# A hybrid decoder block with a top-2 mixture of experts: token rows scattered to expert order by indirect stores, the first expert's rows picked by matrix multiplication

## Chip, cores and metric

The kernel runs on one core of a Trainium2 chip. The metric is the device time of one execution in microseconds (us); lower is better. The engines are PE (matrix multiplication, with PEld for its weight loads), DVE (vector), ACT (scalar functions), POOL (GpSimd) and SP, which here only issues DMAs. They run side by side and wait for one another through semaphores.

## What is computed

One layer on 512 tokens of width 1024, then a final RMSNorm. Cut to what matters here:

```python
mod = silu(c) @ w_ada + b_ada                      # six rows of 1024: sh1, sc1, g1, sh2, sc2, g2
h  = rmsnorm(x, norm1_g) * (1 + sc1) + sh1
x  = x + g1 * (mix(h @ w_in) @ w_out)              # mix: gated short convolution and causal pooling
h2 = rmsnorm(x, norm2_g) * (1 + sc2) + sh2
s  = sigmoid(h2 @ w_router)                        # 16 experts in 4 groups
best group by its two largest (s + bias); the two best experts of that group, weights s normalised
for e in range(16):
    y   = (silu(h2 @ gate[e]) * (h2 @ up[e])) @ down[e]
    out = out + combine[:, e] * y
x = rmsnorm(x + g2 * out, final_g)
```

## The kernel before

Everything is fp32, held as high and low parts: each product of the large matrix multiplications is three passes (high by high, high by low, low by high). ACT makes the high part of a weight tile, DVE (or POOL for the left operands before the experts) the low part, PE multiplies. Tokens are 4 tiles of 128 rows (t = 0 to 3); a width of 1024 is 8 slices of 128 (k) or two halves of 512 (h). PSUM has eight banks. Weights stream by SP's queue into `ring`, six slots of 2 MB.

The program is one instruction list per engine, written out by hand; the order in each list and the semaphore waits set the order of the work. Its stages:

1. adaLN rows: DVE accumulates w_ada slices (`ada`, L776) between other work; PE spreads a row over partitions with a matrix of ones (`spread`, L1290).
2. Input projection, 16 output tiles (`tiles`, L187), then output projection: 8 tiles (n = 16 to 23 in the code's counter NP + h*4 + t; h is the half of the columns). After each, DVE adds the gated result to `x_sb` (`residual`, L887). Between these, PE transposes the new rows and multiplies by the router (`x2_by_channel`, `logits`), ACT sums squares (`square`, L633) and DVE writes the normalised rows `h2` (`norm2_rows`, L909). `between` (L1340) places, among others, sixteen one-column matmuls at L1347 that turn the rows of scale and shift into columns.
3. Selection: DVE ranks the scores (`ranks`, L1002) to the mask of chosen experts (L1032), PE counts ranks (L1401), and DVE builds for each expert a one-hot matrix of its token slots (`token_numbers`, L1040). PE multiplies these by token numbers (`numbers`, L1501), DVE copies the result out as row indices (`read_numbers`, L1050). POOL has stored h2 to DRAM (`store_h2`, L430) and gathers 128 rows for an expert by its indices (`gather`, L453). This is done in six batches of experts, the last three while the first experts run. `warm` (L1413) issues matmuls whose results are not used.
4. Experts 0 to 15: PE transposes the gathered rows (`sel`), ACT and DVE split them (`sel_copy`, `tokens_low`), PE does gate and up (48 matmuls), then the down product of the expert before (24), then transposes of the hidden rows. POOL stores the rows of expert e-2 to `y_rows` and gathers rows for e+2.
5. Tail: `place_slots` (L1109) finds where each token's two expert rows lie in `y_rows`; POOL gathers them (`rows_of`, L473), DVE adds them, then the final norm and the stores. Tokens beyond 128 for one expert go to overflow chunks behind row 2048; with these inputs that branch is not taken.

## Time and profile before

| | |
|---|---|
| Median of 3 runs (range) | 573.36 us (572.08 to 575.05) |
| Profiled execution: its time, its span | 571.41 us, 569.8 us |
| PE, DVE, ACT, POOL busy in the span | 476.9, 473.4, 312.2, 128.2 us |
| Mean granted TensorE clock | 0.932 of full |
| DMA | 167.40 MB, mean 294 GB/s |

The profiled execution is one run; its span goes from the first to the last instruction, and 1.6 us of its time lie around the span. Busy sums do not show which engine bounds which stage; the chain of waits and the timelines do.

### The profile page before, as it was taken

The numbers are of one execution on the slowest core, as the hardware profiler recorded it, in microseconds if no ns is written. First come the engines' busy times: TensorE is split into PE (matmuls) and PEld (weight loads), VectorE is DVE, ScalarE is ACT, GpSimd is POOL, SyncE is SP. The second block draws the span as 40 slices with busy tenths as digits, with TensorE's granted clock in tenths as the row PEclk, the third lists the DMA queues.
The fourth block names the chain that finished last, engine by engine and source line by source line (L and its number), as shares of the span: only waits on it lengthen the run. The fifth ranks groups of instructions, "written<-read, shape, count | busy, mean of one in ns | idle before, by whom it ended". The sixth has DMA issues, their size and how long they took to land.

```text
span 569.8 us, 6514 instructions
## 1 busy us (share of the span) xinstructions
PE 476.9 (84%) x2293; PEld 386.8 (68%) x2293; DVE 473.4 (83%) x486; ACT 312.2 (55%) x415; POOL 128.2 (23%) x123
## 2 busy tenths in 40 slices
PE   0447999999899991778999999999999999999600
PEld 0436777777688871566878888888888888888500
DVE  0786588997849878669999999999999999998756
ACT  3434233232434533328767887778877778776202
POOL 3022445656335420200201012110120101000140
PEclk9966999999989995698999999999999999999855
DMA  8999633756931229666999999999999999945284
GB/s 269 411 393 391 226 142 118 258 216 209 377 151 37 113 78 364 221 191 238 375 360 382 384 415 411 412 412 412 411 412 412 412 412 409 411 167 185 77 314 163
DMA packets 47510, 167.40 MB, mean 294 GB/s; under 512 B 3552, under 2 KB 4096, under 8 KB 47488
## 3 DMA queue, kind: packets, MB, share of 16 engines
q1 hardware_dynamic: 39104, 143.15, 65.6%
q0 software_dynamic: 6384, 22.57, 10.5%
q10 hardware_dynamic: 2000, 1.38, 0.9%
q8 instruction: 13, 0.21, 0.2%
q14 instruction: 9, 0.07, 0.0%
HBM read 154.52 MB, written 12.58 MB: 293 GB/s over the span
## 4 chain that ended last, share of the span: by engine, by line
PE 69%; DVE 18%; issue 3%; ACT 3%; DMA 3%; POOL 2%; SPq 0%; DVEq 0%; POOLq 0%; ACTq 0%
PE bank L1453 42%; PE bank L1307 12%; PE bank L1387 6%; DVE acc L787 4%; DVE ring_low L878 2%; PE bank L1409 2%; POOL low L438 2%; DMA x_sb<-in_x_dram 2%; PE bank L1294 2%; DVE yT L1046 1%; DMA ring<-y_rows,slot_main 1%; PE bank L1476 1%; DVE ring L1244 1%; ACT yT L638 1%; PE bank L1438 1%
## 5 line engine op out<-in xcount | busy, mean ns | idle before, releaser
L1453 PE MATMUL bank<-ring_low,high 128*128 128x512 f32 x368 | 115.7, 394 | 0.0
L878 DVE TENSOR_TENSOR ring_low<-ring,low 128x2048 fp32r<-128x2048 f32 x48 | 108.2, 2282 | 1.2 <-ACT low L623 1.2
L878 DVE TENSOR_TENSOR ring_low<-ring,high 128x2048 fp32r<-128x2048 f32 x48 | 108.3, 2281 | 0.0
L623 ACT ACTIVATE high<-ring 128x1024 fp32r<-128x1024 f32 x96 | 97.2, 1057 | 8.9 <-PE bank L1453 6.6
L623 ACT ACTIVATE low<-ring 128x1024 fp32r<-128x1024 f32 x96 | 97.0, 1057 | 6.2 <-PE bank L1453 6.0
L1453 PEld LDWEIGHTS bank<-ring_low,high 128*128 128x128 f32 x368 | 69.8, 190 | 15.2
L787 DVE SCALAR_TENSOR_TENSOR acc<-ring,c_act,acc 128x1024 f32<-128x1024 f32 x48 | 74.7, 1556 | 4.1
L1453 PE MATMUL bank<-low,high 128*128 128x512 f32 x184 | 59.4, 400 | 3.7 <-DVE low L1143 3.1
L1453 PE MATMUL bank<-high 128*128 128x512 f32 x184 | 59.1, 403 | 2.8 <-DVE low L1088 2.1
L438 POOL TENSOR_TENSOR low<-ring,high 128x512 fp32r<-128x512 f32 x32 | 49.2, 1537 | 49.1 <-ACT high L543 49.0
L1453 PE MATMUL bank<-low 128*128 128x512 f32 x184 | 58.1, 393 | 0.0
L1307 PE MATMUL bank<-high 128*128 128x512 f32 x128 | 54.3, 424 | 4.2 <-DVE low L810 2.8
L1453 PE MATMUL bank<-high,low 128*128 128x512 f32 x184 | 57.2, 392 | 0.0
L543 ACT ACTIVATE high<-ring 128x512 fp32r<-128x512 f32 x32 | 20.2, 631 | 66.5 <-PE bank L1307 60.1
L1307 PE MATMUL bank<-low,high 128*128 128x512 f32 x128 | 50.9, 397 | 0.0
L1307 PE MATMUL bank<-high,low 128*128 128x512 f32 x128 | 50.8, 396 | 0.0
L1453 PEld LDWEIGHTS bank<-low,high 128*128 128x128 f32 x184 | 33.9, 191 | 10.5 <-DVE acc L1107 3.3
L1453 PEld LDWEIGHTS bank<-high 128*128 128x128 f32 x184 | 33.8, 191 | 9.5 <-DVE low L1088 2.3
L1453 PEld LDWEIGHTS bank<-low 128*128 128x128 f32 x184 | 34.9, 190 | 7.6
L1453 PEld LDWEIGHTS bank<-high,low 128*128 128x128 f32 x184 | 34.8, 189 | 7.6
L459 POOL DMA_DIRECT2D y_rows<-acc x15 | 8.6, 574 | 137.0 <-DVE acc L1107 137.0
L438 POOL TENSOR_TENSOR low<-yT,high 128x512 fp32r<-128x512 f32 x16 | 26.8, 1678 | 33.8 <-ACT high L543 33.8
(197 smaller groups left out, 705.4 us busy)
## 6 DMA issues: line engine op xcount, KB each, us to landing
ring<-in_w_gate_up_dram SPq DMA_DIRECT2D x32, 2048.0 KB, 11.2
ring<-in_w_down_dram SPq DMA_DIRECT2D x16, 2048.0 KB, 11.7
ring<-in_w_ada_dram SPq DMA_DIRECT2D x8, 2048.0 KB, 10.9
ring<-in_w_ada_dram SPq DMA_DIRECT2D x8, 1024.0 KB, 17.8
ring<-in_w_in_dram SPq DMA_DIRECT2D x8, 1024.0 KB, 15.2
y_rows<-acc POOLq DMA_DIRECT2D x15, 512.0 KB, 7.0
ring<-in_w_out_dram SPq DMA_DIRECT2D x2, 2048.0 KB, 8.1
x_sb<-in_x_dram SPq DMA_DIRECT2D x4, 512.0 KB, 9.2
```

The lines of the kernel that those rows point to most:

```text
L438: nc.gpsimd.tensor_tensor(wsplit[1][:, b % 2], lhs_half(b), as_f32(wsplit[0][:, b % 2]), ALU.subtract).then_inc(lhs_low, 1)
L459: pool.dma_start(y_dram[e * P:(e + 1) * P, :], y_sb[e % 2]).then_inc(stored[e % 2], 16)
L543: nc.scalar.activation(wsplit[0][:, b % 2], lhs_half(b), ACT.Copy).then_inc(lhs_high, 1)
L623: nc.scalar.activation(to, ring_k[slot_of(kind, e, odd, k // 4)][:, k % 4, :], ACT.Copy).then_inc(piece_high, 1)
L638: nc.scalar.activation(squares[:, 0:4, :], x_sb[:, t, h * HALF:(h + 1) * HALF].rearrange("p (k j) -> p k j", k=4), ACT.Square, accum_out=s ...
L787: V.scalar_tensor_tensor(out=acc[:, j % 2, :], in0=ring_k[ADA_SLOTS[j][k // 4]][:, k % 4, :], scalar=c_act[:, k:k + 1], in1=acc[:, j % 2, ...
L878: V.tensor_tensor(two(low_k[slot][:, k:k + 2, :]), two(ring_k[slot][:, k:k + 2, :]), as_f32(pair_high[at]), ALU.subtract).then_inc(pair_lo ...
L1294: last = mm(bank[b + h][:], ones[:], acc[:, j % 2, h * HALF:(h + 1) * HALF], start=True, stop=True)
L1307: last = mm(bank[n % 4][:], wsplit[w][:, b % 2, k % 4, :], hT[h][:, k, :], start=k == 0 and q == 0, stop=k == KD - 1 and q == 2)
L1387: last = mm(bank[n % 4][:], wsplit[r][:, b % 2, i % 4, :], (wout_high, wout_low)[w](h, i), start=i == 0 and q == 0, stop=i == KD - 1 and q ...
L1409: last = nc.tensor.transpose(bank[5 + k // 4][:, (k % 4) * P:(k % 4 + 1) * P], xg[i][:, k * P:(k + 1) * P], ident[:])
L1453: last = mm(bank[to + h][:], left[a][:, k, :], w[:, h * HALF:(h + 1) * HALF], start=k == 0 and q == 0, stop=k == (KD if kind == GU else KF ...
```

## The change

Token rows go the other way. `token_slots` (a part of the former `place_slots` and `weights`) runs right after the ranks and gives each token its two places; POOL stores each tile of h2 twice with those places as row indices, straight into `y_rows`, and waits for all eight stores. Rows for experts 1 to 15 are then plain loads of 128 consecutive rows. Expert 0's rows are picked by PE: 32 fp32 matmuls of the h2 tiles with one one-hot matrix (`first_hot`). The one-hot matrices of the other experts, the token-number matmuls and the idle matmuls (`WARM = 0`) go.

What comes with it: h2 lives in ring slot 1, so the weight load for that slot waits for the scatter. All of `y_rows` (2944 rows, 12.06 MB) is first filled from `x_sb` by six DMAs on SP's queue during the input projection, and DVE waits for them (`filled`) ahead of the first residual. The rows of scale and shift become columns by a round trip through DRAM (`mod_rows`) and one transpose, in place of the sixteen matmuls. The squares of the first half, the remaining `ada` steps, the `spread` of the last gate and several splits move to earlier places; `residual(1, 1)` and `(1, 2)` move ahead of the norm work of a tile before. `combine` weights are made after expert 2, `final_slots` (the rest of `place_slots`) after expert 3.

```diff
 @block.sync
+            for t in range(NT):
+                sp.wait_ge(x_in[t], 16)
             for j in range(2, 5):
...
                     ada(j, half, ADA_SLOTS[j][half], [ada2_in[n]], 4)
+                    if half:
+                        for i in (2 * (j - 2), 2 * (j - 2) + 1):
+                            n = min(NT, (MAIN + MOST_OVER * P - i * T) // P)
+                            sp.dma_start(y_dram[i * T:i * T + n * P, :].rearrange("(t p) d -> p t d", p=P),
+                                         x_sb[:, 0:n, :]).then_inc(filled, 16)
...
-            gate_up(0, 1, 5)
             ada(5, 0, 0, [ada2_in[6]], 4)
             ada(5, 1, 1, [ada2_in[7]], 4)
+            gate_up(0, 1, 5)
+            sp.wait_ge(scale_ok, 2)
+            sp.wait_ge(bc_ev, 4)
+            for j, row in enumerate((scale2_bc, shift2_bc)):
+                sp.dma_start(mod_dram[j:j + 1, :], row[0:1, :]).then_inc(prm_in, 16)
+            sp.wait_ge(prmT_pe, 1)
+            sp.wait_ge(prm_in, 96)
+            for j in range(2):
+                sp.dma_start(prm[j * KD:(j + 1) * KD, :],
+                             mod_dram[j:j + 1, :].rearrange("a (k p) -> (a k) p", p=P)).then_inc(prm_in, 16)
             sp.wait_ge(ada_ok, 44)
             gate_up(1, 0, 0)
...
-            sp.wait_ge(ada_ok, 48)
+            sp.wait_ge(scattered, 32 * NT)
+            sp.wait_ge(sel_pe, 1)
             gate_up(1, 1, 1)
             sp.wait_ge(piece_pe, 4)
-            for i in range(2):
-                sp.wait_ge(gathered[i], 16)
             gate_up(2, 1, 4)
 @block.gpsimd
+            pool.wait_ge(slots_ok, 1)
+            pool.wait_ge(filled, 16 * 6)
             for t in range(NT):
-                pool.wait_ge(h2_stored[t], 16)
+                pool.wait_ge(h2_ok, 2 * t + 2)
+                for i in range(2):
+                    pool.indirect_dma_start(out=y_dram[:, :],
+                                            out_offset=bass.IndirectOffsetOnAxis(ap=slot_u[:, i, t:t + 1], axis=0),
+                                            in_=h2[t], in_offset=None).then_inc(scattered, 16)
+            pool.wait_ge(scattered, 32 * NT)
+
+            def fetch(e):
+                pool.dma_start(xg[e % 2], y_dram[e * P:(e + 1) * P, :]).then_inc(gathered[e % 2], 16)
...
-            pool.wait_ge(slots_ok, 1)
+            pool.wait_ge(slots_ok, 2)
 @block.vector
             split_out_low(0)
+            ada_next(4)
+            dve.wait_ge(filled, 16 * 6)
             residual(0, 0)
-            ada_next(2)
+            split_out_low(1, 0, 3)
...
+            norm2_rows(3, 1)
             dve.wait_ge(rank_pe, 1)
...
+            V.tensor_tensor(first_hot, q.to_broadcast([P, NT, P]), iota_1[:].unsqueeze(1).to_broadcast([P, NT, P]),
+                            ALU.is_equal).then_inc(hot_ok, 1)
...
+            token_slots()
+            split_low(GU, 0, False, range(1, 2))
...
             tokens_low(0)
-            weights()
-            token_numbers(3)
             expert(0, False)
-            read_numbers(3)
-            token_numbers(4)
             expert(1, True)
...
             expert(2, False)
-            read_numbers(5)
+            weights()
             expert(3, True)
+            final_slots()
...
             hidden_low(E - 1)
-            place_slots()
 @block.scalar
-            act.wait_ge(idx_ok, len(BATCHES))
+            act.wait_ge(sel_pe, 1)
             act.dma_start(final_bc, final_g.rearrange("(a d) -> a d", a=1).to_broadcast([P, D])).then_inc(final_in, 16)
 @block.tensor
                 if (n, i) == (NP + 1, 3):
+                    pe.wait_ge(prm_in, 128)
                     pe.wait_ge(scale_ok, 2)
-                    pe.wait_ge(bc_ev, 4)
-                    for j, row in enumerate((scale2_bc, shift2_bc)):
-                        for k in range(KD):
-                            last = mm(bank[7][:, j * KD + k:j * KD + k + 1], row[:, k * P:(k + 1) * P], ident[:, 0:1],
-                                      start=True, stop=True)
-                    last.then_inc(chan_pe, 1)
+                    nc.tensor.transpose(bank[7][:, 0:2 * KD], prm[0:2 * KD, :], ident[0:2 * KD, 0:2 * KD]).then_inc(chan_pe, 1)
...
             def first_rows():
-                pe.wait_ge(gathered[0], 16)
+                pe.wait_ge(hot_ok, 1)
                 for k in range(KD):
-                    last = nc.tensor.transpose(bank[5 + k // 4][:, (k % 4) * P:(k % 4 + 1) * P],
-                                               xg[0][:, k * P:(k + 1) * P], ident[:])
+                    for t in range(NT):
+                        last = mm(bank[5 + k // 4][:, (k % 4) * P:(k % 4 + 1) * P], h2[t][:, k * P:(k + 1) * P],
+                                  first_hot[:, t, :], start=k % 4 == 0 and t == 0, stop=k % 4 == 3 and t == NT - 1)
```

PE in the selection, before, from the rank counts (`mask`, in `mixbuf`, by `ones_h`) to the first expert's matmuls; `tok_id` marks the token-number matmuls, `high` by `high` the idle ones, `scale_bc` the gathered rows:

```order
L1401 MATMUL bank<-mixbuf,ones_h 128x16 x4
L1507 MATMUL bank<-tok_id,yT 128x1 x8
L1417 MATMUL bank<-high 128x512 x4
L1507 MATMUL bank<-tok_id,yT 128x1 x8
L1294 MATMUL bank<-acc,ones 128x512 x2
L1507 MATMUL bank<-tok_id,yT 128x1 x16
L1417 MATMUL bank<-high 128x512 x8
L1423 MATMUL bank<-ident,scale_bc 128x128 x8
```

The same place of the changed kernel, from the last router product on (`ring` holds the h2 tiles, `yT` the one-hot matrix):

```order
L1303 MATMUL bank<-wr,acc 128x16 x4
L1252 MATMUL bank<-acc,ones 128x512 x2
L1367 MATMUL bank<-mixbuf,before 128x16
L1367 MATMUL bank<-mixbuf,ones_h 128x16
L1367 MATMUL bank<-mixbuf,before 128x16
L1367 MATMUL bank<-mixbuf,ones_h 128x16 x2
L1367 MATMUL bank<-mixbuf,before 128x16
L1367 MATMUL bank<-mixbuf,ones_h 128x16 x3
L1367 MATMUL bank<-mixbuf,before 128x16
L1367 MATMUL bank<-mixbuf,ones_h 128x16 x4
L1384 MATMUL bank<-yT,ring 128x128 x32
L1399 MATMUL bank<-high 128x512 x2
```

The spread of the last gate moved ahead of the counts, and between the counts and the experts 32 products of 128 columns stand in place of token numbers, idle matmuls and transposes.

POOL's DMAs from the selection on, before (`h_rows` is h2 in DRAM; `scale_bc` and `shift_bc` are the two row buffers):

```order
L432 DMA h_rows<-mixbuf 128x1024 x2
L432 DMA h_rows<-work 128x1024
L432 DMA h_rows<-mixbuf 128x1024
L454 DMA scale_bc<-h_rows,idx_main 128x1024
L454 DMA shift_bc<-h_rows,idx_main 128x1024
```

And in the changed kernel (`ring` again holds h2):

```order
L449 DMA y_rows<-ring,slot_u 2944x1024 x8
L455 DMA shift_bc<-y_rows 128x1024
L455 DMA scale_bc<-y_rows 128x1024
L455 DMA shift_bc<-y_rows 128x1024
L455 DMA scale_bc<-y_rows 128x1024
L459 DMA y_rows<-acc 128x1024
```

Four plain stores and a gather for each expert became eight indexed stores, all ahead of the first plain load.

SP's queue ahead of the experts, changed kernel; the fills, the two small round-trip pairs and the last weight loads before the expert loop:

```order
L272 DMA ring<-in_w_ada_dram 128x4x1024 x2
L310 DMA y_rows<-x_sb 128x4x1024
L310 DMA y_rows<-x_sb 128x3x1024
L314 DMA ring<-in_w_out_dram 128x4x1024 x2
L318 DMA ring<-in_w_gate_up_dram 128x4x1024
L272 DMA ring<-in_w_ada_dram 128x4x1024 x2
L318 DMA ring<-in_w_gate_up_dram 128x4x1024
L333 DMA mod_rows<-scale_bc 1x1024
L333 DMA mod_rows<-shift_bc 1x1024
L337 DMA prm<-mod_rows 8x128 x2
```

None of the `y_rows` and `mod_rows` transfers stood there before; the second gate_up load moved behind the last two w_ada loads.

## Rows read from the trace of the kernel before

**Rows 1.** Stretches: length, busy PE, PEld, DVE, ACT, POOL, clock, DMA share, GB/s.
```profile
60.00:130.00 70.00, 69.09 (x287) 53.01 (x285) 58.59 (x50) 21.31 (x36) 37.75 (x27) 1.00 0.50 180
158.00:162.00 4.00, 4.00 (x26) 3.53 (x25) 3.85 (x4) 2.70 (x5) 1.85 (x2) 1.00 0.99 395
162.00:166.00 4.00, 4.00 (x27) 3.62 (x27) 0.36 (x1) 0.00 (x0) 1.48 (x1) 0.88 0.03 10
...
424.00:442.00 18.00, 18.00 (x87) 14.96 (x87) 17.22 (x13) 14.13 (x17) 1.54 (x2) 1.00 1.03 412
549.00:556.00 7.00, 0.00 (x0) 0.00 (x0) 3.66 (x3) 1.38 (x3) 2.55 (x3) 0.50 0.83 285
```
**Rows 2.** Chain of waits, two experts of the loop: start, length, engine, tile, line.
```profile
424.10 10.93 PE bank L1453 x48
...
441.83 10.93 PE bank L1453 x48
```
**Rows 3.** Chain of waits in the output projection.
```profile
160.70 3.46 PE bank L1347 x32
164.16 12.84 PE bank L1387 x48
...
212.97 0.69 DVE x_sb L894
```
**Rows 4.** Timeline of ACT: start, length, line, operation; idle time before, its releaser.
```profile
208.58 0.63 ACT L638 ACTIVATE yT<-x_sb 128x512 f32<-128x512 f32 x1 [4.87 <-DVE x_sb L894]
```
**Rows 5.** Chain of waits from the selection to expert 3.
```profile
220.73 0.23 DVE yT L990
...
225.51 0.24 DVE mixbuf L1032
...
233.01 3.78 PE bank L1294 x4
...
239.10 0.45 PE bank L1423 x4
...
244.15 2.36 DVE yT L1046 x2
...
253.10 1.84 PE bank L1443 x8
...
258.49 1.20 DVE low L1088 x2
...
300.01 5.02 PE bank L1453 x22
```
**Rows 6.** Timeline of PE: the first transposes of the program.
```profile
22.41 6.67 PE L1269 MATMUL bank<-ident,yT 128*128 128x128 f32 x32 [16.73 <-ACT yT L531]
```
**Rows 7.** Timeline of DVE: one half-tile of h2, and first and last step of the slots.
```profile
219.34 0.74 DVE L911 SCALAR_TENSOR_TENSOR mixbuf<-x_sb,stat,scale_bc 128x512 f32<-128x512 f32 x1
...
532.46 0.17 DVE L1112 TENSOR_SCALAR mixbuf<-mixbuf 128x16 f32<-128x16 f32 x1
...
535.95 0.17 DVE L1130 CAST slot_u<-mixbuf 128x8 uint32<-128x8 f32 x1
```
**Rows 8.** POOL's indexed loads: duration min/median/max; two issues; time to landing of L476.
```profile
L454 POOL DMA_INDIRECT scale_bc<-h_rows,idx_main x8: 936/988/2764, 229.1 to 453.9; - x8
...
547.14 1.01 POOL L476 DMA_INDIRECT ring<-y_rows,slot_main x1 [3.24 <-DMA y_rows<-acc]
548.46 1.22 POOL L476 DMA_INDIRECT ring<-y_rows,slot_main x1 [0.31 <-issue]
...
DMA to landing us min/median/max: 4.4/5.8/7.7
```
**Rows 9.** DMA issues: KB each, median us from issue to landing.
```profile
out_dram<-ring SPq DMA_DIRECT2D x8, 256.0 KB, 2.1
```
**Rows 10.** Timelines of SP's and ACT's DMA issues in the tail.
```profile
538.06 3.03 SPq L361 DMA_DIRECT2D y_rows<-acc  x2
...
538.25 0.35 ACTq L739 DMA_DIRECT2D yT<-in_final_g_dram  x1
```

301 lines of the change are left out of this document (109 added, 192 removed).

## Prediction, made before the changed kernel ran

> **What bounds the kernel now.** I read the stretches first. In the expert loop [rows 1] PE is busy for all 18.00 us of 18, DVE for 17.22, and the DMA engines show a share of 1.03 at 412 GB/s: three resources near their limit at once. The chain of waits names the one that counts. Two experts of the loop [rows 2] begin 17.73 us apart and the chain runs through PE's matmuls, 10.93 us for the 48 of gate and up; the other 6.8 us are 24 down matmuls and two sets of transposes, also PE's. So from expert 3 on, where the chain shows a start at 300.01 us [rows 5], an expert costs 17.73 us and only PE work could change that. The change leaves PE's work there as it is. A gain must come from the way to that point or from the tail.
>
> On the way, the chain shows the selection as a row of hand-overs [rows 5]: first ranking step at 220.73, mask at 225.75, spread of the last gate at 233.01, picked rows transposed at 239.10, one-hot work on DVE at 244.15, end of expert 0's gate_up at 254.94, first low part for expert 1 at 258.49. PE is a guest there. In the tail POOL waited 3.24 us for a store of expert rows to land before its last four loads at 547.14 [rows 8].
>
> **Output projection.** At 160.70 the sixteen one-column matmuls take 3.46 us, and the 48 matmuls behind them 12.84 us [rows 3] where 48 take 10.93 at the full clock [rows 2]: the granted clock was 0.88 in that stretch [rows 1], so 1.9 us went to the lower level, 1.2 GHz. The change removes the 3.46 and puts in a wait for a round trip through DRAM. SP issues the write behind four 2 MB weight loads, and the queue runs at 395 GB/s until 162 us and at 10 after [rows 1]. If the write has to wait for that, it starts at 162.1; two small transfers follow each other with an issue of about 0.4 between. The nearest row is 2.1 us for 256 KB [rows 9], so the columns are there at 166.7 at the latest, and at 160.7, without a stall, if the write is not held at all. I take 166.3, near the upper end, since the loads are issued first: PE then idles 5.6 us; after 0.1 for the transpose the 12 matmuls left of that tile take a quarter of 10.93 and the same 1.9 for a low clock, 4.6. PE comes out at 171.0 where it came out at 168.8: +2.2 us.
>
> The Trainium skill, "DMA: Bandwidth & Descriptors", section on the anatomy of one DMA, gives about 2.0 us as the fixed cost of a transfer of any size. By it the columns would come at 162.1 + 2 × 2.0 + 0.4 = 166.5, inside the bounds; no row here shows a 4 KB transfer on SP's queue alone.
>
> Behind it, ACT held the splits for PE back behind squares that wait for DVE, 4.87 us at the last one [rows 4]; the new order issues the splits first. From 171.0 PE has six tiles of 24 matmuls at 5.47 (half of [rows 2]), 7 sets of four transposes at 0.45 [rows 5] and 6 of eight small products at 0.86 [rows 3], 41.1 us: 212.1. The last root of ACT then stands behind a PSUM copy that waits for PE, so DVE gets to the last residual about 1.2 us later; with its 1.4 us it ends at 214.7, against 213.66 [rows 3]: +1.0 us. The six fills of `y_rows` (12.06 MB, 29 us at 412 GB/s) go where the DMA share is 0.50 over 70 us [rows 1]; I cost them at nothing. Without that cover a late w_ada load would hold DVE and, through it, the tiles: up to 5 us.
>
> **Selection.** From the last residual to the first ranking step passed 7.07 us, and 5.02 to the mask [rows 3, 5]; both contain the same work after the change, so the mask comes at 226.8. Then a half-tile of h2 (1.39 us [rows 7]) moved behind the mask, one small step (0.24) and the one-hot matrix for expert 0 (0.6, half of one of the two in the 2.36 us row [rows 5]): 229.05. The 32 fp32 products are 64 instructions. The nearest row is the transposes of the same shape: 0.208 us each at the start of the program [rows 6], 0.11 at 239.10 [rows 5]. PE comes from a pause at the low clock. In the selection before, the clock was back at its full level soon after 3.78 us of dense matmuls [rows 5]; I take 4 us low (19 instructions) and 45 at 0.11: 9.0 us, bounds 7.0 and 13.3. They end at 238.1, and gate_up of expert 0 runs without its stall on DVE, since the one-hot work and weights are out of its way: 249.0, against 254.94.
>
> That is not yet the gain, because expert 1 needs the scatter. DVE's slots take 3.66 us (first to last step [rows 7]) and six more small steps at 0.24: 234.2. Then eight indexed stores. None is in the trace; an indexed load of the same 512 KB is. POOL can issue one every 1.32 us (547.14 to 548.46), the first lands after 4.4 [rows 8], and four of them held the DMA engines for 7 us, 1.75 each [rows 1]. So the last lands at 234.3 + 4.4 + 7 × 1.75 = 251.0; by POOL's issue alone it would be 247.9. I take 251.0, as stores and loads move the same bytes. Behind it on POOL stands the load of expert 1's rows, and on SP the weights for slot 1, 4.2 MB more and a down load, with which it shares the engines: 5.5 us (between 4.4 and 7.7, median 5.8 [rows 8]): 256.7. PE has been idle since 249.0, so the eight transposes cost 1.7; a copy and the first subtraction 0.6 each (half of 258.49's 1.20 [rows 5]): gate_up of expert 1 starts at 259.6, against 259.1. PE's 5.9 us are spent waiting for the scatter.
>
> If DVE's one-hot work still stood between, expert 1 would go as before: 40.9 us from 259.1 to 300.01 [rows 5]. It is gone, and with it the token-number matmuls of PE; of the weights seven small steps stay, behind expert 2, where DVE has caught up. So expert 1 takes 10.93 + 1.9 for a low clock + 6.8 and expert 2 17.73: expert 3 starts at 296.8. That is **−3.2 us** on the way to the loop.
>
> **Tail.** `place_slots` left DVE, but PE's last matmuls end no sooner, so the last rows are stored as before (issues from 538.06 [rows 10]). What changes is what that store shares the engines with: two of the indexed loads and the 512 KB load of `final_g` (issued at 538.25 [rows 10]) go out before it. A 256 KB store alone lands in 2.1 [rows 9], so it is down when POOL has issued its fourth load, and the wait of 3.24 [rows 8] goes: **−3.0 us**, bounds 0 and −3.24.
>
> **Sum.** 571.41 − 3.2 − 3.0 = 565.2 us against the profiled execution. The median of the runs is 1.95 above that execution, so I put the median at **567.2 us**, −1.1%. Less than about 0.5% (2.9 us) cannot be told from no change here.
>
> **Rivals.**
> *A, the scatter is the slow step.* Each microsecond it lands after 251.0 is a microsecond lost. At 257 the whole gain is gone, at 260 the kernel is slower by 0.5%. For it: one of the indexed loads took 2.76 us on POOL instead of 0.96 [rows 8]; with eight in a row each at 2.76 + 0.31 the last lands at 234.3 + 7 × 3.07 + 4.4 = 260.2, and the time is 576.4. Against it: the median is 0.99, and DVE has few instructions to run in that stretch. The Trainium skill, "SBUF — State Buffer", section "Who interferes with whom", has a DVE instruction with two SBUF inputs block a POOL instruction that reads SBUF; the low parts of the weights are such instructions, and the loop, where they fill DVE, shows POOL's median unharmed.
> *B, the scatter runs at POOL's issue rate.* 247.9 instead of 251.0: 564.1.
> *C, the early stage pays.* A late load behind the fills, or a longer round trip: +5, 572.2. Against it: the share of 0.50.
> *D, the loop gives it back.* With a DMA share of 1.03 [rows 1], a PE that comes earlier may find its weights late; then only the tail is left, 570.4. Against it: the chain in the loop shows no DMA.
> A clock that stays low through the 32 products is no rival: 13.3 us and a slow start end expert 0 at about 255, still before 256.7.
>
> **How the numbers follow.** Forecast 0.42 (564 to 570 by its own bounds), A 0.22, B 0.18, C 0.10, D 0.08. From 562.5 (B with the whole of the tail's bound) to 576 (A nearly in full) no more than 2 in 10 is left out. Faster by over 0.5% means under 570.5: the forecast, B and half of D, with a little off for errors in the tail, 0.64. Within 0.5%: half of A, half of C, the rest of D, 0.20. Slower: the rest, 0.16.
>
> **What would show it.** PE idle before the one transpose near 160 to 166; last residual near 214.7; the 32 products starting near 229 and taking 9 us; the last scatter landing near 251 and PE idle before expert 1's transposes; expert 3 at 296.8; experts 17.73 apart; POOL's last four loads from about 544. I am wrong if the stores take much more or less than 1.75 each, if DVE rather than the rows is what expert 1 waits for, or if POOL still waits for the last store.

## The result, and the profile after

The changed kernel takes 570.97 us (median of 18 runs, 569.62 to 573.36), the kernel before, on the same chip, 573.66 (18 runs, 570.66 to 575.05). The ratio is 0.9960, 95% interval 0.9946 to 0.9975: faster by 2.7 us, 0.4%, just under the bound of 0.5% that the prediction set. Forecast were 567.2 us and −6.2. The direction held and the time lies in the range; the size is less than half of what was forecast.

The profiled execution of the changed kernel took 571.73 us with a span of 570.1, against 571.41 and 569.8 before. One pair of executions thus shows no gain at all, where the medians show 2.7 us. Further profiles of both kernels (below) say why.

The chain of waits of the changed kernel, in order of time: start, length, engine, tile, line.

```profile
149.13 14.22 DMA mod_rows<-shift_bc
...
165.37 12.91 PE bank L1351 x48
...
213.21 0.70 DVE x_sb L892
...
217.71 3.62 PE bank L1252 x4
...
221.84 0.59 ACT gate_bc L674
...
227.73 0.67 DVE ring L909
...
229.28 0.69 DVE yT L1031
...
248.58 4.08 DMA y_rows<-ring,slot_u
...
252.94 8.02 DMA shift_bc<-y_rows
261.01 1.99 PE bank L1375 x8
...
283.95 10.95 PE bank L1414 x48
...
313.31 0.87 PE bank L1375 x8
...
507.94 0.87 PE bank L1375 x8
```

Read it from the last residual, which ends at 213.91 (213.21 + 0.70), 0.25 us later than before [rows 3]. Then come the selection, the scatter, whose last store lands at 252.66, and 8.02 us for the fetch of expert 1's rows: that is the longest step on the way to expert 1's first matmul, and PE idles through it. At 313.31 PE does the transposes for expert 4, and from there to 507.94, eleven experts on, the chain is PE's alone, 17.69 us an expert.

The timeline of the same kernel, instructions of four engines put in order of time, with the idle time ahead of each and what ended it:

```profile
165.14 0.23 PE L1313 MATMUL bank<-ident,prm 16*128 16x16 f32 x1 [3.62 <-DMA prm<-mod_rows]
...
222.71 0.23 DVE L980 TENSOR_TENSOR yT<-mixbuf,bias_bc 128x64 f32<-128x64 f32 x1 [1.65 <-ACT mixbuf L676]
...
230.03 9.12 PE L1384 MATMUL bank<-yT,ring 128*128 128x128 f32 x64 [1.68 <-DVE yT L1031]
...
234.75 2.29 DVE L876 TENSOR_TENSOR ring_low<-ring,high 128x2048 fp32r<-128x2048 f32 x1
...
235.14 2.81 POOL L449 DMA_INDIRECT y_rows<-ring,slot_u  x1 [29.81 <-DVE slot_u L1061]
238.25 0.98 POOL L449 DMA_INDIRECT y_rows<-ring,slot_u  x1 [0.30 <-issue]
...
240.80 2.74 POOL L449 DMA_INDIRECT y_rows<-ring,slot_u  x1 [0.30 <-issue]
...
261.01 1.97 PE L1375 MATMUL bank<-ident,shift_bc 128*128 128x128 f32 x8 [10.94 <-DMA shift_bc<-y_rows]
...
547.18 1.22 POOL L473 DMA_INDIRECT ring<-y_rows,slot_main  x1 [1.89 <-DMA y_rows<-acc]
```

The fp32 products took 9.12 us, forecast 9.0. DVE waits 1.65 us for the sigmoid of the router scores, which was not foreseen: on ACT it stands behind the two copies of the last gate, and these wait for PE's spread, 3.62 us at the low clock. Three of POOL's eight scatter instructions take 1.9 to 2.8 us. PE waits 10.94 us for the rows, forecast 7.7 (249.0 to 256.7). In the tail POOL's wait is 1.89, where 3.24 stood [rows 8] and none was forecast.

The stretches around the selection (length, busy PE, PEld, DVE, ACT, POOL, clock, DMA share, GB/s):

```profile
215.00:230.00 15.00, 6.06 (x27) 3.34 (x26) 12.49 (x38) 8.67 (x13) 0.00 (x0) 0.50 0.58 235
230.00:250.00 20.00, 19.97 (x112) 17.79 (x112) 12.04 (x26) 5.10 (x6) 12.27 (x8) 0.91 0.44 174
250.00:300.00 50.00, 37.52 (x173) 30.61 (x173) 37.30 (x27) 32.33 (x39) 3.27 (x6) 0.90 0.98 378
```

The DMA engines are half empty up to 250 and full from there: the scatter's end releases 6 MB of weights and two fetches at once. Here lies the largest error of the forecast.

### The profile page after: what moved, and what is told of

Same layout as the page of the kernel before. It is cut to its first block, busy times and chain, and to the rows that moved or that the text cites. A ratio compares the mean times of both kernels' runs of the same rounds, so it can differ in the third digit from the quotient of the medians.

```text
span 570.1 us, 6272 instructions
## 1 busy us (share of the span) xinstructions
PE 473.1 (83%) x2178; PEld 386.0 (68%) x2178; DVE 462.7 (81%) x471; ACT 311.5 (55%) x415; POOL 123.1 (22%) x124
## 4 chain that ended last, share of the span: by engine, by line
PE 66%; DVE 14%; DMA 8%; POOL 4%; issue 3%; ACT 3%; SPq 1%; POOLq 0%; DVEq 0%; ACTq 0%
PE bank L1414 41%; PE bank L1265 11%; PE bank L1351 7%; DVE acc L785 4%; DMA mod_rows<-shift_bc 2%; PE bank L1375 2%; DVE ring_low L876 2%; POOL y_rows L449 2%; DMA x_sb<-in_x_dram 2%; POOL low L437 2%; DMA shift_bc<-y_rows 1%; PE bank L1252 1%; PE bank L1303 1%; DMA ring<-y_rows,slot_main 1%; PE bank L1437 1%
## 5 line engine op out<-in xcount | busy, mean ns | idle before, releaser
L785 DVE SCALAR_TENSOR_TENSOR acc<-ring,c_act,acc 128x1024 f32<-128x1024 f32 x48 | 76.9, 1603 | 4.3
L537 ACT ACTIVATE high<-ring 128x512 fp32r<-128x512 f32 x32 | 20.2, 631 | 66.8 <-PE bank L1265 60.2
L1414 PEld LDWEIGHTS bank<-high 128*128 128x128 f32 x184 | 33.4, 188 | 8.3 <-DVE ring_low L876 1.4
L1265 PEld LDWEIGHTS bank<-high 128*128 128x128 f32 x128 | 24.6, 192 | 13.3 <-issue 6.0
```

Of the source, the lines that this page charges most:

```text
L537: nc.scalar.activation(wsplit[0][:, b % 2], lhs_half(b), ACT.Copy).then_inc(lhs_high, 1)
L785: V.scalar_tensor_tensor(out=acc[:, j % 2, :], in0=ring_k[ADA_SLOTS[j][k // 4]][:, k % 4, :], scalar=c_act[:, k:k + 1], in1=acc[:, j % 2, ...
L1265: last = mm(bank[n % 4][:], wsplit[w][:, b % 2, k % 4, :], hT[h][:, k, :], start=k == 0 and q == 0, stop=k == KD - 1 and q == 2)
L1414: last = mm(bank[to + h][:], left[a][:, k, :], w[:, h * HALF:(h + 1) * HALF], start=k == 0 and q == 0, stop=k == (KD if kind == GU else KF ...
```

## The experiments

Each was timed beside the kernel before on the same chip. All results (each of the two kernels was timed twice more in this way); "way" is the time from the end of the last residual to expert 4's transposes in the one profiled execution. The edits below are shown shortened; in them gate_up(e, half) loads 2 MB of expert e's gate and up weights, down(e) its 2 MB of down weights, and fetch(e) its rows. A "2 MB load" is one of the first two.

| run | edit to the changed kernel | median us | ratio to before, 95% interval | way, us |
|---|---|---|---|---|
| after_again | none | 570.46 | 0.9955 (0.9933 to 0.9977) | 99.2 |
| after_third | none | 570.56 | 0.9962 (0.9945 to 0.9979) | 98.9 |
| before_again | the kernel before, unedited | 573.50 | 1.0006 (0.9989 to 1.0023) | 98.9 |
| before_third | the kernel before, unedited | 573.11 | 0.9993 (0.9975 to 1.0010) | 101.0 |
| rows_first | weights wait for the rows | 571.51 | 0.9974 (0.9954 to 0.9994) | 98.3 |
| staged | transfers one after the other | 571.16 | 0.9954 (0.9937 to 0.9971) | 99.2 |
| rows_staged | both | 571.52 | 0.9960 (0.9940 to 0.9980) | 99.5 |
| score_first | sigmoid ahead of copies | 569.67 | 0.9943 (0.9922 to 0.9963) | 98.9 |
| early_work | DVE's work into its wait | 569.57 | 0.9917 (0.9890 to 0.9945) | 98.0 |
| idle_matmuls | 52 idle matmuls | 569.17 | 0.9929 (0.9902 to 0.9955) | 97.3 |
| one_input | DVE's low parts, one input | 569.00 | 0.9911 (0.9893 to 0.9928) | 97.0 |
| front_best | rows_staged, score_first, early_work | 570.13 | 0.9944 (0.9924 to 0.9965) | 97.4 |
| pick_two | expert 1 picked by PE too | 574.59 | 1.0034 (1.0015 to 1.0053) | 103.9 |
| h2_slot3 | h2 in another ring slot | 570.59 | 0.9961 (0.9942 to 0.9979) | 99.2 |
| slot3_rows | that, and weights and expert 2's rows wait for the rows | 565.64 | 0.9868 (0.9847 to 0.9890) | 96.1 |
| slot3_best | that, score_first, early_work | 564.75 | 0.9847 (0.9821 to 0.9872) | 95.5 |
| slot3_sooner | that, 2 MB beside the scatter | 570.66 | 0.9943 (0.9922 to 0.9964) | 98.9 |
| final_late | final_g loaded as before | 571.62 | 0.9958 (0.9942 to 0.9975) | 99.5 |

My theory after the first result was that the rows of expert 1, not PE's work, set the way to the loop, because their fetch shares the engines with weights released at the same moment. Rivals: a fetch behind a scatter is slow by itself; the clock; DVE; the sum of the bytes; and that nothing is lost there, the profiles being chance.

### Both kernels again: where the 2.7 us lie

> The changed kernel once more, unedited, for a second profile. The first pair of profiles showed expert 3's place in the chain 2.4 us later than before and the spans equal, while the medians of 18 runs differ by 2.7 us. If the profiles only fell on different sides of their runs' spread, this one comes within 1 us of 570.97 us, the rows of expert 1 land again near 261 and the ratio to before is 0.995 to 0.997. If the front of the program is what varies, the landing of the last scatter or of the rows moves by more than 1 us between the two profiles.

> The changed kernel unedited, a third profile, and the one that the three runs beside it are compared with. The two profiles so far have expert 4's transposes at 313.31 and 313.40 and the last four loads 4.8 and 4.6 us behind the last expert's output; this one should have 313 to 314.5 and 4.4 to 5.2; ratio to before 0.994 to 0.998.

> The kernel before, unedited, for a second profile. Its first profiled execution, 571.41 us, lay 2.25 us under the median of its runs; the changed kernel's two lay 0.8 over and 1.5 under. If that first profile was a fast one of its kind, this one has a span of 571 to 573 and expert 4's transposes (310.93 in the first) near 312 to 313, as late as in the changed kernel; then the change loses nothing on the way to the loop and the gain of 2.7 us in the medians is the tail's and the loop's. If it is typical, the place is again within 0.5 of 310.9 and the medians contradict the profiles. Ratio to itself 0.998 to 1.002.

> The kernel before, unedited, a third profile, for the breakdown by stretches. From the end of the last residual to expert 4's transposes the two so far took 97.3 and 98.9 us (the changed kernel 99.4, 99.2 and 98.9), from the end of the last expert's output to the end of the span 29.1 and 28.9 (the changed kernel 27.8, 26.9 and 25.5), from expert 4's to expert 15's transposes 195.03 both times (194.63 all three). If these are the kernel's and not one execution's, this one has 97 to 99, 28.5 to 29.5 and 195.0; ratio to itself 0.998 to 1.002.

Each kernel has three profiles. By stretch, in us (last residual's end; way from there to expert 4's transposes; eleven experts to expert 15's; from there to the last expert's output; tail to the end of the span):

| | residual | way | loop | last expert | tail | span |
|---|---|---|---|---|---|---|
| before | 213.66 | 97.27 | 195.03 | 34.75 | 29.09 | 569.8 |
| | 213.78 | 98.92 | 195.03 | 34.56 | 28.91 | 571.2 |
| | 212.87 | 100.99 | 195.04 | 34.66 | 29.15 | 572.7 |
| after | 213.91 | 99.40 | 194.63 | 34.40 | 27.76 | 570.1 |
| | 214.16 | 99.24 | 194.63 | 34.71 | 26.86 | 569.6 |
| | 212.98 | 98.92 | 194.63 | 34.69 | 25.48 | 566.7 |
| mean after − before | +0.2 | +0.1 | −0.4 | −0.1 | −2.35 | −2.4 |

The sum of the stretches, −2.4, agrees with the medians. The way to the loop, forecast at −3.2, gained nothing that three executions of each kernel can show (those of before differ by 3.7 us among themselves); the tail gave 2.35 of a forecast 3.0; the loop was 0.4 shorter, which nobody forecast. The expected 313 to 314.5 missed in after_third (311.90) because its residual came 1 us sooner; its way was as long. Its last four loads began 3.4 us behind the last expert's output, not 4.4 to 5.2. Of before, the second profile came as expected, and the third left the expected 97 to 99: the first profile, on which the whole prediction rests, had the shortest way of the three. In its chain, against the chain and PE's timeline of the third profile:

```profile
267.17 5.70 PE bank L1453 x24
...
310.93 0.88 PE bank L1409 x8
```
```profile
268.49 7.33 PE bank L1453 x24
...
313.86 0.88 PE bank L1409 x8
```
```profile
268.49 0.70 PE L1453 MATMUL bank<-low,high 128*128 128x512 f32 x2 [2.23 <-DVE ring_low L878]
...
269.73 1.05 PE L1453 MATMUL bank<-low 128*128 128x512 f32 x2
```

The same 24 matmuls took 5.70 us in the one and 7.33 in the other. In the third profile the pairs at 1.05 us, the lower level of the clock, come behind PE's wait for DVE; in the first they came ahead of it (260.64 to 264.05), where that wait hid them. This is 1.6 of the 3.7 us between the two. Against a way of 99.06, before's mean, the same step of the prediction would have promised 5.0 us (3.2 + 1.8).

### The fetch beside weight loads

> One wait is added on SP: the loads of gate_up(1, 1), gate_up(2, 1) and down(1), 6 MB, go out when expert 1's rows have landed, not when the scatter has. Theory (the loads of weights slow the fetch of expert 1's rows): the fetch takes 4.0 to 5.5 us in place of 8.0, the rows land near 257.5, expert 1's gate_up starts near 261 in place of 264.4; the weights come about 4.5 us later, so expert 1's second half or its down product waits for them, and the time is 568 to 573. Rival (a fetch straight behind a scatter takes 8 us whatever else runs): the rows land near 261 again, the weights come 8 us later, and the time is 575 to 579.

```diff
 sp.wait_ge(sel_pe, 1)
+sp.wait_ge(gathered[1], 16)
 gate_up(1, 1, 1)
```

> Of the five transfers that the changed kernel sends off when the scatter has landed, only expert 1's rows and gate_up(1, 1) go out at once; down(1) waits for gate_up(1, 1) to land, gate_up(2, 1) for down(1), and the fetch of expert 2's rows for that of expert 1's. The bytes are the same, 7 MB. Theory (transfers that nobody needs yet slow the two that PE waits for): rows land 5 to 6 us after their issue in place of 8.0, gate_up(1, 1) 6.5 to 8 in place of 13, both ahead of need, expert 1's gate_up starts near 261.5, expert 4's transposes, at 313.4 in the changed kernel, come 2 to 3 us sooner, and the time falls by 1.5 to 3 us to about 568.5. Rival (the sum of the bytes is the bound, whatever their order): down(1) and gate_up(2, 1) land late enough that PE waits for them, and the time stays within 1 us of 570.5.

```diff
 gate_up(1, 1, 1)
-sp.wait_ge(piece_pe, 4)
-gate_up(2, 1, 4)
 sp.wait_ge(piece_pe, 8)
+sp.wait_ge(slot_in[1], 16)
 down(1, 5)
+sp.wait_ge(slot_in[5], 32)
+gate_up(2, 1, 4)
...
 fetch(1)
+pool.wait_ge(gathered[1], 16)
 fetch(2)
```

The chain of rows_first, and that of staged:

```profile
250.82 3.96 DMA shift_bc<-y_rows
254.86 9.02 DMA ring<-in_w_gate_up_dram
```
```profile
251.83 7.94 DMA shift_bc<-y_rows
```

With no weight load beside it the fetch takes 3.96 us (only the fetch of expert 2's rows follows, 0.6 us behind); with one 2 MB load 7.94, as much as with three (8.02, 7.99, 8.23 in the three unedited profiles). So the fetch is slow because of the one load sent off a moment ahead of it, and the half of my theory that blamed the other loads fell, with no gain in the time. The Trainium skill, "DMA: Bandwidth & Descriptors", section "Queues, rings and completion order", has each DMA engine serve its queues in turn, one packet each. By equal turns the fetch would end after 1 MB, an estimate of 3.96 + 1.3 = 5.3 us; the measured 7.9 is longer, and the measurement decides.

But rows 4 us sooner made no faster kernel: in rows_first the chain goes on to gate_up(1, 1), which lands at 263.9 and which PE then waits for, through DVE's low part (2.65 us at 269.46). Both edits together, with gate_up(1, 1) as the only load behind the rows:

> Behind the scatter the transfers go one after the other in the order in which PE needs them: expert 1's rows alone, then gate_up(1, 1), then down(1) with expert 2's rows, then gate_up(2, 1). The two runs before it showed the fetch at 3.96 us with no load beside it and at 7.94 with one 2 MB load beside it, and gate_up(1, 1) at 9.0 us with two more loads beside it. Theory (order is what counts; 7 MB are 17 us of the engines' time in all): rows land 4.0 us behind their issue, near 255.5, gate_up(1, 1) 5.5 us later, near 261.3, expert 1's gate_up starts near 258.8 and its second half waits about 2 us for the weights; expert 4's transposes come 3 to 4 us before 313.4, time 567 to 568. Rival (DVE, not the transfers, sets the stretch): expert 1 starts sooner, PE waits longer for low parts behind it, and the time falls by under 1 us.

```diff
 sp.wait_ge(sel_pe, 1)
+sp.wait_ge(gathered[1], 16)
 gate_up(1, 1, 1)
 (then as in staged, fetch(2) behind slot_in[1])
```

No gain: the rival's time, but not its cause, DVE. The rows landed after 3.62 us, but each of the three loads in a row took 7.7 to 10 us, the last landing at 282.4, and PE waited for it. Loads that wait for one another leave the engines empty between them, 284 GB/s at a DMA share of 0.75 here:

```profile
251.00:283.00 32.00, 23.46 (x100) 18.87 (x101) 21.93 (x15) 17.40 (x21) 2.21 (x4) 0.89 0.75 284
```

against 384 GB/s at 0.99 in the unedited kernel from 253 to 283:

```profile
253.00:283.00 30.00, 20.45 (x91) 16.46 (x92) 18.80 (x14) 18.40 (x22) 2.15 (x4) 0.83 0.99 384
```

### The other suspects one by one

> On ACT the sigmoid of the router scores goes ahead of the two copies of the last gate, which wait for PE's spread at the low clock; the copies are needed only by expert 0's output rows. Theory (every microsecond ahead of the scatter is a microsecond of the time): DVE's first ranking step comes 1.6 us sooner, near 221.1, mask near 226.1, slots near 233.2, expert 1's rows near 259.3, and the time falls by 1.3 to 1.7 us. Rival (the DMA engines or the loop set the end): the mask comes sooner but the time stays within 0.5 us.

```diff
-act.wait_ge(gate2_pe, 1)
-(two copies to gate_bc)
 act.wait_ge(raw_ok, 1)
 nc.scalar.activation(route[0], route[0], ACT.Sigmoid)
+act.wait_ge(gate2_pe, 1)
+(two copies to gate_bc)
```

POOL's first scatter came 19.5 us after the residual in place of 20.9 to 21.2, 1.5 us sooner; the way became 0.3 us shorter, the median 0.8 us (570.46 to 569.67 on the same chip), within the intervals; the theory wanted 1.3 to 1.7. The rest was given back at the scatter and the fetch (8.47).

> Work that does not depend on expert 1's rows is moved into DVE's and ACT's wait for them: the splits and the low part of weights 2 and 3 of gate_up(1, 0) ahead of the copy of the rows, and the seven small steps of the gate weights from behind expert 2. No transfer changes. Theory (in this stretch DVE, which idles 8 to 10 us in the wait for rows and has no gap from there to 305, sets when PE gets on): DVE has 4.1 us less to do behind the rows, the 48 matmuls of expert 1's gate_up take 11 to 12 us in place of 13.9, the transposes at 313.4 come 2.5 to 4 us sooner, time 566.5 to 568. Rival (the weights' transfers set it): DVE and PE wait for gate_up(1, 1), 13 us after 252.7, or the loads behind it, and the time falls by less than 1 us.

```diff
 silu(e)
+split(GU, 1, True, range(2, 4))      # on ACT, ahead of the rows
 sel_copy(e + 1)
...
 split_low(GU, e + 1, not odd, range(1))
+split_low(GU, 1, True, range(1, 2))  # on DVE, ahead of the rows
+weights()
 tokens_low(e + 1)
```

> Idle matmuls are put into PE's two waits: 12 behind the spread of the last gate, 40 behind expert 0's gate_up, up to about 260. Theory (the clock costs only where PE itself is waited for): the 64 product instructions take 7 to 8 us in place of 9.1 and expert 0 ends sooner, which nobody waits for; the eight transposes of expert 1's rows take 0.9 in place of 1.98, and the time falls by 0 to 1.1 us. Rival (leaving the idle matmuls out cost the change its gain): the time falls by 2 us or more.

```diff
-WARM = 0
+WARM = 12
...
 first_gate_up()
+for _ in range(40):
+    mm(bank[7][:], chunk_high[7][:, 0:P], chunk_high[7][:, 0:HALF], start=True, stop=True)
 sel(1, 1, 16)
```

These two belong together. PE's timeline at the start of expert 1, one row of after_again, one of early_work and two of idle_matmuls (pairs of matmuls):

```profile
264.45 1.05 PE L1414 MATMUL bank<-ring_low,high 128*128 128x512 f32 x2
```
```profile
263.32 1.06 PE L1418 MATMUL bank<-ring_low,high 128*128 128x512 f32 x2
```
```profile
263.68 0.62 PE L1414 MATMUL bank<-ring_low,high 128*128 128x512 f32 x2
...
267.09 0.73 PE L1414 MATMUL bank<-high 128*128 128x512 f32 x2 [0.97 <-DVE ring_low L876]
```

After its wait PE runs the first pairs at 1.05 us, the lower level of the clock (1.2 GHz), in place of 0.62. With idle matmuls in the wait the clock stays up, and PE meets DVE's late low part instead (so it does in the changed kernel's first profile, where the clock was up at once and the 48 matmuls took 12.8 us). With DVE's part done early the clock is low and the 48 matmuls still take 13.6 us: neither theory's 11 to 12 nor the weights of its rival. Each stop hides behind the other, and the edits shortened the way by only 1.2 us (early_work) and 1.9 (idle_matmuls; between its theory's 1.1 and its rival's 2). The 12 idle matmuls in the earlier wait did not speed up the products, which took 9.59 us and not the expected 7 to 8. The two edits together were not run, but slot3_best below has both stops gone: DVE's part is early, and the granted clock is 1.00 from 257 to 268, where after_again has 0.50 from 263 to 269.

```profile
257.79 0.62 PE L1419 MATMUL bank<-ring_low,high 128*128 128x512 f32 x2
```

There the 48 matmuls take 11.0 us (257.22 to 268.25), as early_work's theory had it.

> The three low parts of expert 0's gate_up that DVE works out while POOL issues the scatter are made by an instruction with one input in SBUF, a product with a small constant, in place of a subtraction with two; what is left out is the true low part of these weights. The changed kernel's trace has three of POOL's eight scatter instructions at 1.9 to 2.8 us in place of 0.97, each while such a subtraction runs. Theory (DVE's subtractions hold POOL up): all eight take 0.95 to 1.0, POOL has issued the last near 245.3 in place of 249, the last lands near 249 to 250 in place of 252, the time falls by 1.5 to 3 us. Rival one (the long ones are due to the DMA queue): still 1.9 to 2.8 for some. Rival two (the DMA engines limit the scatter at 0.5 MB in 1.3 to 1.75 us): all eight short, but the last lands within 1 us of 252 and the time stays.

```diff
+if kind == GU and isinstance(e, int) and e == 0 and i:
+    V.tensor_scalar(low, ring, 2.0 ** -12, None, ALU.mult).then_inc(pair_low, 1)
+    continue
 V.tensor_tensor(low, ring, high, ALU.subtract).then_inc(pair_low, 1)
```

The first low part and the first scatter instruction in its timelines:

```profile
235.62 1.22 DVE L877 TENSOR_SCALAR ring_low<-ring 128x2048 fp32r<-128x2048 f32 x1
...
236.00 1.75 POOL L449 DMA_INDIRECT y_rows<-ring,slot_u  x1 [29.50 <-DVE slot_u L1065]
```

POOL ends 0.91 us after DVE does (237.75 against 236.84), exactly as in the changed kernel (237.95 against 237.04): it stands still while DVE's instruction runs, with one input in SBUF as with two. The instruction is merely shorter, 1.22 for 2.29. So "all eight take 0.95 to 1.0" was wrong, and yet the theory holds: DVE holds up POOL, the first long one shrinks by what DVE shrinks (1.06 us and 1.07), the other two to 1.47 and 1.71, the last store lands 15.3 us after the slots in place of 16.6 to 17.8, and the ratio is 0.9911, outside the intervals of the unedited kernel. (Part of it is DVE's own: its three instructions are 3.0 us shorter in all.) The Trainium skill, "SBUF — State Buffer", section "Who interferes with whom", names both kinds, a DVE instruction with two SBUF inputs and one in a fast mode with two ports; the trace agrees for both, as far as a single-input instruction of 0.6 ns an element in place of 1.1 is such a mode. That was rival A's mechanism: it was right for three instructions of eight. Shortening the three DVE instructions gave back 1.3 to 2.5 us at the scatter; POOL was still held while they ran.

### The second expert by TensorE

> Expert 1's rows too are picked by TensorE's 64 instructions of fp32 products right behind expert 0's gate_up, from a one-hot matrix that DVE makes behind the slots; the fetch of expert 1's rows is gone, the fetch of expert 2's stays. down(1) is loaded ahead of the scatter's end, gate_up(1, 1) when the scatter has landed and the products have read h2, gate_up(2, 1) last. Theory (PE's 10.9 us of waiting for the scattered rows of expert 1 are what took the gain): the products run 250.1 to 257.2 at the full clock, gate_up of expert 1 starts near 258.5 in place of 264.4, expert 3's transposes come near 308 in place of 313.3, and the time falls by 4 to 6 us to 565 to 567. Rival (the weights' transfers set when expert 1 and 2 end): PE waits for gate_up(1, 1) or for expert 2's weights instead and the time falls by under 2 us.

```diff
 first_rows(0)
 first_gate_up()
-sel(1, 1, 16)
+first_rows(1)
...
+sp.wait_ge(piece_pe, 8)
+down(1, 5)
 sp.wait_ge(scattered, 32 * NT)
-sp.wait_ge(sel_pe, 1)
+sp.wait_ge(sel_pe, 2)
 gate_up(1, 1, 1)
...
-fetch(1)
 fetch(2)
```

```profile
249.55 7.16 PE bank L1385 x64
256.77 10.46 DMA ring<-in_w_gate_up_dram
```

The theory fell. Of the rival the cause held and the time did not. The rows of expert 1 were there at 256.7 without any fetch, and the kernel became slower than before. The products read h2, which lies in the ring slot of gate_up(1, 1); that load could start only then and took 10.46 us beside the other loads, and PE waited for the low part behind it (7.70 us, to 272.80). This showed that rows and weights are two waits, and that taking away one shows the other.

### h2 out of the way of expert 1

> Ring slots 1 and 3 change roles up to the experts: w_out's second half and the early w_ada pieces go where the other was, and the normalised rows h2 lie in slot 3, which is needed first by expert 2, in place of slot 1, which expert 1 needs. So gate_up(1, 1) is loaded at 212, when the engines are idle, and gate_up(2, 0) is sent off behind the scatter. No other wait changes, and the bytes behind the scatter are the same. Theory (expert 1's second weight half, held back by h2, is a wait of its own behind the rows): the fetch still takes 8 us beside a 2 MB load, but the 48 matmuls of expert 1 take 11 to 12.5 us in place of 13.9 and expert 4's transposes come 1 to 2 us sooner. Rival (DVE's backlog is all): the 48 matmuls and expert 4 as before within 0.5 us.

> As the run beside it with h2 in slot 3, and behind the scatter only expert 1's rows are fetched; the 6 MB of weights, in the order down(1), gate_up(2, 0), gate_up(2, 1), and expert 2's rows wait for them to land. Theory (with gate_up(1, 1) out of the way, the rows alone set expert 1's start): rows 3.5 to 4 us behind their issue, near 256, expert 1's gate_up starts near 259.5 in place of 264, expert 4's transposes near 309 to 310.5, time 566 to 568. Rival (the 6 MB, now 4 us later, are waited for by experts 1 and 2): expert 4's transposes after 312 and no gain.

```diff
-h2 = [ring_k[1][:, t, :] for t in range(NT)]
+h2 = [ring_k[3][:, t, :] for t in range(NT)]
 (and slots 1 and 3 exchanged for w_in, w_ada and w_out)
 down(0, 2)
-gate_up(2, 0, 3)
+gate_up(1, 1, 1)
 sp.wait_ge(scattered, 32 * NT)
 sp.wait_ge(sel_pe, 1)
+sp.wait_ge(gathered[1], 16)          # slot3_rows only; also fetch(2) behind it
-gate_up(1, 1, 1)
+down(1, 5), gate_up(2, 0, 3), gate_up(2, 1, 4)   # h2_slot3: gate_up(2, 0), gate_up(2, 1), down(1)
```

The chain of h2_slot3, and that of slot3_rows:

```profile
252.43 8.27 DMA shift_bc<-y_rows
...
264.13 13.61 PE bank L1414 x48
```
```profile
251.40 3.76 DMA shift_bc<-y_rows
...
308.46 0.87 PE bank L1376 x8
```

This is the pair that decides. h2_slot3 alone gave its rival's result, 13.61 us and no gain; slot3_rows went past its theory. Against the unedited kernel's 0.9962 on the same chip: the slot freed 0.9961 (h2_slot3), both 0.9868 (slot3_rows); rows alone on the engines, on another chip, 0.9974 against 0.9955 (rows_first). Neither does anything alone; together they give 4.9 us. The traces say how: in rows_first PE begins expert 1 41.7 us behind the residual (unedited 45.8 to 47.1), but then needs 20.2 us to expert 2's transposes in place of 16.0 to 17.1; in slot3_rows the two are 42.9 and 16.4. slot3_rows also loads down(1) first and holds back the fetch of expert 2's rows; what these two add was not run apart. The rows have to come without a load beside them, and the loads that they push back must be ones that PE needs only later. The way became 3.1 us shorter; the rest of the 4.9 is not placed, as the tail of single executions differs by as much.

> The same with the sigmoid ahead of the gate copies and with the low part of weights 2 and 3 of expert 1 and the seven steps of the gate weights moved into DVE's wait. Theory (three waits in a row, scatter, rows, DVE, each paid in full): scatter down near 251, rows near 254.8, expert 1's gate_up near 258 and 11 us long, expert 4's transposes near 305 to 307, time 562 to 565, ratio to before 0.980 to 0.986. Rival (the 6 MB behind the scatter are the last bound): PE waits for down(1) or gate_up(2, 0), expert 4's transposes at 309 or later, ratio 0.989 or more.

> The fastest version so far, in which gate_up(2, 0) or (2, 1) landed at 277.3 and PE waited for expert 2's low parts until 284.2, with one change: gate_up(2, 1) goes out as soon as expert 0 has left its slot, near 246, beside the last stores of the scatter, so that only 4 MB stand behind the rows in place of 6. Theory (the bytes behind the scatter are the last bound): the scatter lands 1 to 2 us later and the rows with it, expert 2 waits 3 to 4 us less, expert 4's transposes come 1 to 2 us sooner than 309.2, time 562.5 to 564. Rival (a 2 MB load beside the scatter costs the scatter what it gains later): the rows land 3 us or more later and the time is 564.5 or more.

```diff
+sp.wait_ge(piece_pe, 4)              # slot3_sooner only
+gate_up(2, 1, 4)
 sp.wait_ge(scattered, 32 * NT)
```

The edit is to slot3_best. The chain of slot3_best, and that of slot3_sooner:

```profile
250.07 3.65 DMA shift_bc<-y_rows
...
254.81 22.49 DMA ring<-in_w_gate_up_dram
...
309.17 0.87 PE bank L1380 x8
```
```profile
247.20 9.59 DMA y_rows<-ring,slot_u
257.07 3.65 DMA shift_bc<-y_rows
```

slot3_best, 564.75 us, beats both kernels (its time is the theory's, the place of expert 4, 309.17, the rival's), and its gain over slot3_rows (0.9847 against 0.9868) lies inside the intervals. Its chain runs through the 6 MB behind the rows, which land at 277.3, and from there through the splits to PE, which waits 2.80 us until 284.15: the rival had that right, and the front stops there. Moving 2 MB ahead of the scatter's end (it went out at 243.27) is no way out: the last store then takes 9.59 us in place of 3.8 and the gain is gone, about the same price as for the fetch.

> The staged order of the run beside it, with the sigmoid ahead of the gate copies and with the work that does not need expert 1's rows moved into DVE's wait. Theory (transfers and DVE are two waits in a row, each worth its own few us): scatter 1 to 1.6 us sooner, rows near 254.5, no DVE gap in experts 2 and 3; expert 4's transposes near 306 to 308, time 564 to 566, ratio to before 0.983 to 0.987. Rival (the loop's weights then come late and give it back): expert 4's transposes no sooner than 310, ratio 0.990 or more.

Its edit is rows_staged, score_first and early_work together, with h2 left in slot 1. Chain of waits:

```profile
260.96 9.92 DMA ring<-in_w_down_dram
270.90 9.48 DMA ring<-in_w_gate_up_dram
```

Expert 4 came at 310.66 and the ratio was 0.9944: the rival's values. With h2 in slot 1 the loads that PE waits for are the ones pushed back.

### The tail

> The load of final_g is sent off at the time at which the kernel before sends it, with the first half of the last expert's rows (near 539.7) in place of 532.5; nothing else changes. Theory (the tail's gain comes from this load alone, 512 KB at 400 GB/s or 1.3 us, not from the slots' earlier place): the last store lands 1.2 to 1.6 us later behind its issue, POOL's wait before its last four loads grows from 1.9 to about 3.2, and the time rises by 1.0 to 1.6 us to 571.5 to 572.1. Rival (the load is hidden; the gain comes from POOL's earlier loads): the wait stays at 1.9 and the time within 0.5 us.

```diff
-act.wait_ge(sel_pe, 1)
+act.wait_ge(y_ok, 2 * E - 1)
 act.dma_start(final_bc, final_g...)
```

```profile
549.37 1.17 POOL L473 DMA_INDIRECT ring<-y_rows,slot_main  x1 [2.90 <-DMA y_rows<-acc]
```

POOL's wait is 2.90 us against 1.89, 2.00 and 0.79 in the unedited profiles; the theory had about 3.2. The time (0.9958 against 0.9955 and 0.9962) shows no loss, and the tail, 27.9, is at the edge of the unedited 25.5 to 27.8. Inconclusive: the load of final_g is part of the shorter wait, and how much of the tail's 2.35 us it brings stays open.

## Why the prediction was wrong in size

The step that failed is "That is −3.2 us on the way to the loop": from the end of the last residual to expert 3 it added up to 82.1 us, and 87.3 to 87.8 were measured. The terms that it had wrong are the fetch of expert 1's rows, 5.5 us for a measured 8.0 to 8.2, and the way to the first ranking step, carried over at 7.07 for a measured 8.5 to 8.8. Its terms against the three profiles of the changed kernel:

| step | predicted | first profile | the other two |
|---|---|---|---|
| residual to mask | 12.1 | 13.8 | 13.5, 13.5 |
| mask to slots | 7.4 | 7.1 | 7.1, 7.1 |
| slots to last store landed | 16.8 | 17.8 | 17.0, 16.6 |
| to the rows of expert 1 | 5.7 | 8.3 | 8.3, 8.5 |
| to its first matmul | 2.9 | 3.4 | 3.4, 3.4 |
| to expert 3's gate_up | 37.2 | 37.3 | 38.3, 38.1 |
| sum | 82.1 | 87.8 | 87.6, 87.3 |

(The printed 256.7 is 0.2 more than its terms, 251.0 + 5.5; the 296.8 counts without that 0.2, so the sum holds.)

**Mis-sized most: the rows.** "5.5 us (between 4.4 and 7.7, median 5.8 [rows 8])" knew of the sharing but took its price from POOL's indexed loads in the tail, beside which no 2 MB load runs. The measured 8.0 to 8.2 lie above its upper bound. The run without a load beside it gave 3.96, the runs with one or more 7.9 to 8.5. That this is the cause is shown (rows_first, staged, slot3_sooner), and so is why curing it alone brings nothing (h2_slot3, slot3_rows).

**Missed: the sigmoid.** The prediction carried the 7.07 us to the first ranking step over as "the same work" (the 5.02 from there to the mask came out exactly). The new order on ACT put the sigmoid behind copies that wait for PE, and DVE waits for it, 1.65 us in the first profile and 1.3 in the others. Putting it back gained 1.5 at the scatter and about nothing at the end.

**The scatter: right in size by luck.** 16.8 us were forecast, 16.6 to 17.8 measured, but not because each store holds the DMA engines for 1.75 us. POOL's issue sets the pace, 1.26 to 1.29 us from one store to the next where nothing holds it up: that is rival B's mechanism. Three long POOL instructions, held by DVE (one_input), add what is missing: rival A's, in part. The last store landed 37.2 to 38.8 us after the residual in place of 36.3, and 1.4 to 1.7 of that is the later first ranking step.

**Experts 1 and 2** were costed without DVE. The 48 matmuls of expert 1 took 12.8 us as forecast in the first profile, but that is luck: DVE stopped them, not the low clock. In the other two they ran at the low clock and took 13.9 and 13.6. DVE's low parts made PE wait once more, in the middle of expert 3, which lies behind the table's last row:

```profile
307.61 0.70 PE L1414 MATMUL bank<-low,high 128*128 128x512 f32 x2 [0.48 <-DVE ring_low L876]
```

Expert 3 began at 283.95 + 10.95 + 0.87 + 5.46 + 0.44 = 301.7, and its 48 matmuls took 11.6 us, to 313.31, in place of 10.93. In early_work, which makes the gate weights earlier, this wait is gone: from expert 3's transposes to expert 4's it takes 17.7 us in place of 18.4.

**A baseline of one.** The sum was made against an execution whose way to the loop was 1.8 us shorter than the mean of three; this alone made the forecast smaller, and so hid part of the error.

**Right or nearly so:** the round trip through DRAM (PE idle 3.62, forecast 5.6, and the residual 0.25 behind its old time, forecast +1.0; the write stood behind the weight loads until 163.35, and the read back took 1.37 us from start to landing, less than the 2.0 that the prediction quotes); products 9.12 for 9.0; fills for nothing; the early stage and the loop, which gave nothing back (rivals C and D fell); and the tail's direction: −2.35 for −3.0, with a wait that shrank from 3.1 to 3.5 down to 0.8 to 2.0 instead of going. There "A 256 KB store alone lands in 2.1" was no price for this store, which landed 4.7 us after its issue (542.4 to 547.1) in the first profile. Two of POOL's indexed loads run beside it; what they cost it was not run apart.

## What to carry to other kernels

A transfer that an engine waits for is priced by what else is released at the same moment, not by its own size: here 0.5 MB took 4 us alone and 8 beside 2 MB. When a buffer is reused to hold something a little longer, follow the load that it holds back, for its new place may be where the DMA engines are full; here freeing it and sending the urgent transfer off alone were worth nothing singly and 4.9 us together. And where steps are a few microseconds, profile the kernel before more than once: its own executions differed by 3.7 us in the very stretch.

## What the runs showed that was not expected

- A 2 MB load beside a 512 KB transfer cost it 4 to 6 us whichever way it went: the fetch rose from 3.5 to 4.0 us to 7.9 to 8.5, the last of the eight indexed stores from 3.8 to 9.6.
- Indexed stores of 512 KB take POOL 0.96 to 0.98 us each; the three that met a DVE instruction from SBUF to SBUF took 1.9 to 2.8 and ended 0.8 to 0.9 us after it.
- In eleven experts the changed kernel takes 194.63 us in all three profiles and the kernel before 195.03 to 195.04. Some edits that leave these experts alone (early_work, idle_matmuls, rows_first, one_input, front_best) have 195.07, so the 0.4 us cannot be put down to the change. Nothing here says what they are due to.
